# Spare TensorE products in the two waits ahead of the last feed-forward of a hybrid diffusion backbone

### Which function is being tuned?

```python
def pre(x, mod_j, gain):
    shift, scale, _ = mod_j
    return rmsnorm(x, gain) * (1 + scale) + shift

def swiglu(h, w_in, w_out):
    g, u = jnp.split(h @ w_in, 2, axis=-1)
    return (jax.nn.silu(g) * u) @ w_out

def ffn_sublayer(x, mod_j, g_pre, g_post, w_in, w_out):
    h = pre(x, mod_j, g_pre)
    return x + MACARON_W * mod_j[2] * rmsnorm(swiglu(h, w_in, w_out), g_post)
...
        yl, yc = diff_mixer(...)                                   # sub-layer n = 4
        xl = xl + mod_l[1][2] * rmsnorm(yl, norm_post[l, 1])
        xl = ffn_sublayer(xl, mod_l[2], ...)       # sub-layer n = 5
```

### What was edited?

A helper is added that issues a given number of products of the constant identity block (stationary) and the constant ones block (128 columns moving) into the first 128 columns of bank 5, each starting its accumulation anew, with no wait and no signal. It is called twice in TensorE's program at the end of sub-layer n = 4: with 16 between the sum of the mixer's squares and the ones products, and with 12 behind the ones products. Nothing reads what they write, and nothing else is changed.

```diff
+            def spare_products(count):
+
+                for i in range(count):
+                    mm(bank[:, 5, 0:P], ident, ones, start=True, stop=True)
...
                     e = post_event(n, 0)
                     post_sum(e)
+                    spare_products(16)
                     ones_sum(pre_event(5, 0), range(4))
+                    spare_products(12)
```

### Where does the old version spend its time?

The page is one execution under the profiler, slowest core; times in us unless marked ns, Lnnn a source line. Parts: engine busy times, 40 slices in busy tenths (PEclk is TensorE's granted clock), DMA queues, the critical chain, the costliest instruction groups (busy, mean ns, idle before and its releaser), DMA issues.

```text
span 2396.6 us, 35104 instructions
## 1 busy us (share of the span) xinstructions
PE 2305.4 (96%) x13789; PEld 1951.2 (81%) x13789; DVE 1354.7 (57%) x2169; ACT 574.9 (24%) x1475; POOL 185.5 (8%) x252
## 2 busy tenths in 40 slices
PE   6999999999999999899999999999999999979998
PEld 3788889964546888788888999888899968568997
DVE  4377748564544777346776585677646521545531
ACT  3111111222223454431111113211111211542210
POOL 1100000001111333000000000000000000000000
PEclk7999999999999999999999999999999999999999
DMA  8555548532220000123555584355456523023562
GB/s 289 200 160 175 177 116 234 133 95 81 61 66 22 1 1 1 36 71 110 179 167 164 147 216 142 97 174 176 143 134 156 158 71 106 18 71 124 175 180 66
DMA packets 311468, 293.11 MB, mean 122 GB/s; under 512 B 6713, under 2 KB 292019, under 8 KB 311219
## 3 DMA queue, kind: packets, MB, share of 16 engines
q1 hardware_dynamic: 290611, 215.90, 30.4%
q0 software_dynamic: 20736, 75.51, 10.2%
HBM read 290.34 MB, written 1.05 MB: 122 GB/s over the span
## 4 chain that ended last, share of the span: by engine, by line
PE 89%; DVE 5%; ACT 3%; issue 2%; DMA 1%; SPq 0%; POOL 0%; DVEq 0%; POOLq 0%; ACTq 0%
PE bank L810 38%; PE bank L932 17%; PE bank L664 13%; PE bank L1010 3%; PE bank L774 2%; PE bank L1308 2%; PE bank L1130 2%; PE bank L1141 1%; PE bank L1069 1%; DMA mring<-in_w_mod 1%; PE bank L642 1%; DVE room L2369 1%; PE bank L1100 1%; PE bank L700 1%; PE bank L1151 1%
## 5 line engine op out<-in xcount | busy, mean ns | idle before, releaser
L810 PE MATMUL bank<-hs,ring 128*128 128x256 f32 (+1 forms) x2112 | 446.8, 356 | 7.5 <-ACT hs L1480 5.4
L810 PEld LDWEIGHTS bank<-hs,ring 128*128 128x128 f32 x2112 | 366.0, 192 | 56.6 <-issue 13.2
L932 PE MATMUL bank<-big,ring 128*128 128x128 f32 x2904 | 330.2, 275 | 0.0
L932 PEld LDWEIGHTS bank<-big,ring 128*128 128x128 f32 x2904 | 327.4, 192 | 0.2
L810 PE MATMUL bank<-room,big 128*128 128x256 f32 (+1 forms) x1408 | 296.7, 353 | 0.3
L810 PEld LDWEIGHTS bank<-room,big 128*128 128x128 f32 x1408 | 242.1, 191 | 27.8 <-DVE room L2051 1.1
L1921 DVE SCALAR_TENSOR_TENSOR mring<-mring,cond 128x1024 f32<-128x1024 f32 x196 | 240.2, 1278 | 8.6 <-DMA mring<-in_w_mod 8.6
L664 PE MATMUL bank<-hs,ring 128*128 128x512 f32 (+2 forms) x592 | 233.4, 548 | 0.0
L664 PEld LDWEIGHTS bank<-hs,ring 128*128 128x128 f32 (+1 forms) x592 | 109.8, 188 | 105.8 <-issue 102.2
L544 POOL DMA_DIRECT2D mring<-in_w_mod x144 | 76.2, 530 | 1079.0 <-DVE mring L1915 492.1
L810 PE MATMUL bank<-room,ring 128*128 128x256 f32 (+1 forms) x704 | 150.0, 356 | 2.5 <-ACT room L1516 1.8
(11 more groups left out here) (318 smaller groups left out, 3176.0 us busy)
## 6 DMA issues: line engine op xcount, KB each, us to landing
ring<-in_ffn_w_in SPq DMA_DIRECT2D x88, 1024.0 KB, 5.9
ring<-in_ffn_w_out SPq DMA_DIRECT2D x56, 1408.0 KB, 7.2
mring<-in_w_mod POOLq DMA_DIRECT2D x144, 512.0 KB, 4.0
ring<-in_gdn_w_in SPq DMA_DIRECT2D x16, 1024.0 KB, 5.7
ring<-in_diff_w_in SPq DMA_DIRECT2D x12, 1024.0 KB, 5.1
ring<-in_gdn_w_out SPq DMA_DIRECT2D x4, 1024.0 KB, 5.0
ring<-in_diff_w_out SPq DMA_DIRECT2D x4, 1024.0 KB, 4.9
cst<-in_consts SPq DMA_DIRECT2D x1, 1344.0 KB, 10.2
```

Source lines behind the costliest of these rows:

```text
L810: last = mm(bank[:, (g0 + b) % 4, 0:width], w[:, k, jj * P:(jj + 1) * P], rhs[:, k, 0:width], start=start and k == 0, stop=(k == KC // 2 - ...
L932: last = mm(bank[:, (go + b) % 4, 0:P], w[:, k, :], rhs[:, k, :], start=start and k == 0, stop=(k == FH - 1), skip_group_check=True)
```

### How fast was the old version?

| what | value |
|---|---|
| time, median of 3 runs | 2397.53 us (2396.16 to 2398.89) |
| the profiled execution | 2398.3 us, span 2396.6 us |
| TensorE matmul busy | 2305.4 us, 96% of the span |
| VectorE busy | 1354.7 us, 57% |
| ScalarE busy | 574.9 us, 24% |
| TensorE's share of the chain that ended last | 89% |
| mean granted TensorE clock | 0.984 of full speed |

### What was predicted before the run?

The prediction took a serial chain from the last mixer to the last feed-forward, not TensorE's work, as the bound. Gains of about 2.0 and 1.7 us made 3.7, taken as 3.2: 2394.3 us, range 2391.7 to 2397.2.

### What happened to the run time?

About level: a run takes 0.16% less time than it did.

With the change the kernel takes 2393.22 us (median of 20 runs, 2391.07 to 2397.31) against 2397.97 us (20 runs, 2394.73 to 2400.57). The ratio is 0.9984, with a 95% interval of 0.9978 to 0.9990: 3.8 us of 2398, between 2.4 and 5.3. The two medians themselves lie 4.75 us apart, inside this interval.

A forecast was written before the change was run, and what follows sets the result against it.

The forecast's parts named there:

- First term: At the ones products after the last mixer: they end near 2157.8 instead of 2160.08 us, about 2.0 us reaching the end.
- Second term: At the first 60 feed-forward products: held at full clock, they take some 6.8 us instead of 8.53, 1.7 us more gained.
- The sum: From the last mixer's handover to the kernel's end: gains of about 2.0 and 1.7 us, 3.7 us in all.
- The discount: In the waits that remain: the clock may still drop once, leaving 2 to 3 us; 3.2 us was taken.
- The way to a slower kernel: In both waits: clock falls all the same, first feed-forward product starts at 2168.4 instead of 2163.97 us, kernel about 2402 us.

### Why was the prediction right, and where its terms were off?

- **The main cause.** The change keeps TensorE's granted clock at the 2.4 GHz level through two waits in the kernel before, in which it fell to the 1.2 GHz level: the wait for the squares of the latents, ahead of the ones products that sum them, and the wait for the first feed-forward input. That is 3.4 of the measured 3.8 us. Between the sum of the mixer's squares and the end of the first 64 feed-forward instructions the granted clock was 0.75 on average before and 1.00 after, and the stretch took 22.73 instead of 26.15 us. The Trainium skill, "TensorE: Matmul & The Clock Gate", section "What's actually happening", says that the default of this clock is the throttled state and that activity releases it; the traces of the kernel before and of the changed one agree, with 0.50 behind idle stretches of 5.03 and 3.89 us and 1.00 where spare products fill them.
- **It is so in most executions.** The mean granted clock of the whole span was 0.986 to 0.990, 0.988 on average, in 31 executions of the changed kernel, and 0.983 to 0.987, 0.985 on average, in 54 of the kernel before. The 13.6 us that the trace of the kernel before has at the half level in this stretch are worth 13.6/2/2396.6 = 0.0028 of it.
- **Both sets count, each for what stands behind it.** With 16 spare products ahead of the ones products alone, these took 4.31 instead of 6.15 us, and the first 60 feed-forward instructions 9.60 us. With 16 spare products behind the ones products alone, these took 6.30 us, and the 60 instructions 6.96. The forecast treated the gain as two separate terms. In the traces they don't simply add up: at the end of the first 64 feed-forward instructions the 16 ahead alone gained 0.77 us, the 16 behind alone 1.43 us, and 16 and 12 together 3.42 us, since with the first set alone the clock fell later and took back part of the first term. And 12 behind the ones products alone gained nothing (ratio 1.0005, 0.9996 to 1.0014), though 12 were enough behind the first set.
- **It is the filling, not the interruption.** With 4 spare products ahead of the ones products and 3 behind them, the ones products took 6.13 us and the 60 instructions 8.52, and the ratio to the kernel before was 0.9998 (0.9989 to 1.0008).
- **Fitting in the wait.** The prediction had 16 products take 3.6 us and 12 take 2.7; they took 3.73 and 2.84 with their drain, against waits of 5.03 and 3.89 us. With 32 and 24 they take 7.3 and 5.5 us, lie on the chain that ends last, and 1.27 us of the 3.42 is gone.
- **First term, off in size.** The prediction had the ones products, at full clock, end 1.0 us behind the last square, and counted 2.0 us for them at the end. They ended 1.45 us behind it (2155.29 against 2153.84), and the gain was 1.84 us. The step that was off: four instructions were counted after the last square, while the chain shows eight in a row behind the third square (from 2153.30 us, 2.01 us long with their drain), as the products of the third square were still running when the fourth was there. For that reason VectorE's weight sums, ending at 2155.68, did not hold up the reciprocal, which started at 2155.84 behind the root.
- **Second term.** 1.7 us was forecast, by 60 instructions at 0.111 us and a drain; 8.53 - 6.96 = 1.57 us came.
- **The sum.** 3.7 us was the full sum. 1.84 + 1.57 = 3.41 us came in the stretch it was made for, and 0.35 us more from a weight block of the last feed-forward that landed in 5.03 instead of 5.39 us, which the sum did not have. In the other six traces it landed in 5.11 to 5.24 us, whatever the counts of spare products, and in 5.11 us with 16 and 12 once more, so this is most likely spread and no effect of the change. That the sum of 3.7 us comes so near the 3.77 us of the traced pair is in part luck.
- **The discount.** The prediction took 3.2 us instead, 2394.3 us, as the clock might still drop once in what is left of the waits. Neither of two traces with 16 and 12 shows such a drop, and the measured gain is 3.8 us by the ratio (2393.22 us, a median 4.75 us below that of the kernel before). The doubt had ground, though: 12 spare products alone behind the ones products, with the same remainder of idle time, lost the clock as the 60 instructions began, and that kernel came out at 1.0005 (0.9996 to 1.0014).
- **The way to a slower kernel,** that the clock falls all the same under the spare products, did not come up in any trace: it never fell while they ran.
- **Kept to the end.** The prediction had all that follows shift with TensorE. It did: from the start of the unbroken run of feed-forward products to the last instruction it is 200.61 us before and 200.63 after.
- **The size** stayed within 0.2% of 2398 us, as forecast with a chance of 0.83: the ratio is 0.9984 (0.9978 to 0.9990), with only the far end of the interval beyond it.

### What carries over to other kernels?

Where TensorE waits some microseconds for a short serial chain of other engines, look at the granted clock of the products right behind the wait: if it is 0.50, the wait costs twice, and spare products into a free bank give back the second part, here 3.4 us of 2398 in two places. Size them to end just ahead of the wait's end, since too few (4 and 3, or 12 behind the ones products alone) bring nothing, and too many (32 and 24) stand on the critical path themselves. Where one wait follows another, fill both: with only the first filled, the clock fell behind the second and took back more than half of the first gain. Measure the effect from a milestone ahead of the change in the same trace, because whole executions of this kernel differ by more than the effect (2394.73 to 2400.57 us before the change).

### What did the runs show of the hardware?

- The fall of the clock does not follow the end of work by a fixed delay. Reckoned from the one-microsecond stretches in which the granted clock changes, in the kernel before it fell 3.2 us after the sum of the mixer's squares and 2.3 us after the ones products. With 16 spare products ahead of the ones products alone it fell 4.5 us after the ones products, with 12 behind them alone 3.2 us after the spare products, and with 4 and 3 it fell 2.3 us after the four and 5.0 us after the three. In three of these falls (4.5, 3.2 and 5.0 us) TensorE had by then begun the first feed-forward instructions again. The Trainium skill says on its page "TensorE: Matmul & The Clock Gate", section "What's actually happening", that the window in which the activity is watched runs freely and doesn't start over with the kernel, and it explains by this why the rise of the clock at a kernel's start comes at a varying point. That the falls spread as well agrees with it; no run here shows the cause.
- The clock can fall when TensorE is at work again: with 12 products behind the ones products alone it fell under the 60 feed-forward instructions, and with 16 ahead alone in the 0.43 us between the first pairs. What that costs depends on how long the half level then lasts: with 16 ahead alone the clock was 0.50 until about 5.6 us into the 60 instructions, which took 9.60 us; in the kernel before until about 3.3 us into them (8.53 us), and with 12 behind alone until about 3.5 us into them (8.59 us). So filling one wait can make the work behind the next one slower than it was.
- Instructions on the constant blocks (identity and ones) held the clock as real data did: it stayed at 1.00 for 7.3 us of them with 32 and 24.
